# First expert block ahead of the loop, table products between its chunks, fp32 gather and biases

## The chip, the cores and the metric

The kernel runs on one core of a Trainium2 chip. The metric is the time of one execution on the device in microseconds, as the median of several runs. The engines are named as in the profile: PE is TensorE, DVE is VectorE, ACT is ScalarE, POOL is GpSimd, SP is SyncE, which issues the DMAs here.

## What is computed

One layer of a hybrid encoder on 256 tokens of width 1024 in fp32: a mixing part (differential attention and a Hyena convolution), and then the part that matters here, top-4-of-32 experts:

```python
logits = (tok @ router_w + router_b).astype(jnp.float32)
top_logit, top_e = lax.top_k(logits, TOP_K)
top_w = jax.nn.softmax(top_logit, axis=-1)
...
g = jnp.minimum(xb @ w_gate[e] + b_gate[e], SWIGLU_LIMIT)
u = jnp.clip(xb @ w_up[e] + b_up[e], -SWIGLU_LIMIT, SWIGLU_LIMIT)
a = (u + 1.0) * (g * jax.nn.sigmoid(SWIGLU_ALPHA * g))
return a @ w_down[e] + b_down[e]
...
out = jax.ops.segment_sum(y, slot_tok, num_segments=T + 1)[:T]
```

Each expert has three 1024x1024 fp32 matrices, 12 MB. Behind the experts come a gated embedding add and a final norm.

## The kernel before

The mixing part and the routing run once, straight through. VectorE and TensorE then turn the routing into tables: each expert with tokens gets blocks of up to 64 tokens; the tables say for each block its expert's place in the order of loading (`load16`, which becomes `loaded`), which third of the ring its weights lie in (`turn`), whether its expert's last block has at most 32 tokens (`narrow`), and at which position of which block each token stands (`posb`), with its weight (`wb`).

Weights come as chunks of 2 MB, six to an expert: gate, up, gate, up, down, down, each with half of the rows. The ring has nine chunk slots, so one expert and a half fit. SyncE issues the loads in this order, each as soon as TensorE has counted up `used` for the chunk that lay in the slot. The expert loads of the second expert from its fourth chunk on wait for the first chunk of the first expert's last block, and so on from expert to expert. Experts 0 and 1 are loaded ahead of the routing, so far as there is room. In this run 31 of the 32 experts have tokens; experts 0, 3, 8 and 10 have two blocks and one later expert has two wide ones, in all 36 blocks, 11 of them wide and 25 narrow.

All engines run a loop over blocks `b`, with the sequence on TensorE:

- `open_biases` (L931) or `open_biases_narrow` (L947): the biases of gate and up, picked by a product with `onehot`, open the sums;
- `gate_up` (L939), four chunks, 64 columns at a time on both halves of the array, or `gate_up_narrow` (L955), two pairs of chunks, 32 columns at a time on four quarters;
- `scatter` (L913) of the block before, into sums that stay open in PSUM over the loop;
- transposes of `selw` (L1017), `gather` of the next block's tokens for the first three of eight k (L903), transposes of the activation `act` (L1025, in a narrow block L1029), `gather` for the other five;
- `down` (L975) or `down_narrow` (L966).

VectorE has the clipping and products of the activation (L1411 to L1417, in a narrow block L1426 to L1432), and the selection `sel` for the next gather (L1392); ScalarE has the sigmoid and copies out of PSUM (`xg` at L587).

To pick tokens and biases exactly in bf16, the kernel splits them into three bf16 parts (`PARTS`): tokens by ScalarE's copies (L538) and POOL's subtractions (L412), biases, loaded three times, by POOL (L401). Each gather has thus 8 x 2 x 3 products of 64 columns, each bias a stationary side of 96 rows. Ahead of the loop TensorE has, in this order: positions and counts (L853 to L857), block counts (L860, L861), transposes (L864, L865), tables by block (L870 to L879), the first gather (L903), the sums opened with the down biases (`open_sums`, L895), the expert table (L885 to L889).

Of the kernel before, what the change touches and what calls it, by code (L numbers as in the profile page):

```python
# [16 lines left out]
BF16 = mybir.dt.bfloat16  # L17
I32 = mybir.dt.int32
ALU = mybir.AluOpType
# [29 lines left out]
PARTS = 3  # L49
# [12 lines left out]
for _name, _n in (("gmix", KD), ("gffn", KD), ("cw", 36), ("cb", 12), ("dskip", 4), ("gn", 4), ("subln", 1), ("b1", 1),  # L62
                  ("binner", 2), ("freq", 3), ("lq", 2), ("lk", 2), ("cf", TI), ("eps6", 1), ("eps5", 1),
                  ("first", 1), ("ident", P), ("rot", P), ("blk", P), ("tri", P), ("ones", P),
                  ("slot2", 2 * SLOTS), ("slot4", 4 * NARROW), ("blkno", NBT), ("blk64", NBT), ("tri32i", NE)):
    COLS[_name] = (sum(n for _, n in COLS.values()), _n)
# [7 lines left out]
def build(nc, a, out):  # L74
    with ExitStack() as ctx:
# [10 lines left out]
        small = sb("small", [P, 256])  # L86
        rw = sb("rw", [P, KD, NE])
        rb = sb("rb", [P, NE])
        work = sb("work", [P, WORK])

# [60 lines left out]
        tok = place(0, 2048).rearrange("p (i d) -> p i d", i=TI)  # L151
        bias_in = place(2048, 2 * D, PARTS * NE)
# [30 lines left out]
        sel = tiny(160, SLOTS).bitcast(BF16).rearrange("p (i s) -> p i s", i=TI)  # L183
        rt = sb("rt", [P, 640 + 2 + NBT])
# [19 lines left out]
        oh3 = rts(574, (NBT + 1) // 2, PARTS * NE).bitcast(BF16)  # L204
        onehot = rts(604, SLOTS // 2, PARTS * NE).bitcast(BF16)
        round3, turn = rts(636, 1, NX), rts(637, 1, NX)
        first_slot = rts(639, 1, NE)
        few = rts(640, 1, NX)
        ohl = rts(641, NBT, NX)
        counts = rts(641 + NBT, 1, NE)  # L210
# [14 lines left out]
        def half(n, c):  # L225
# [12 lines left out]
        names = ("V Y a aTe aTs aTt aTv cnt conv dT dTs df dout en eraw ers essq estd ew ex f1 fa fd fdif "  # L238
                 "fin fo fs fsq fstd fsum fsum2 g gate gm gsig gx gxs h2 h2T h2Ts h2Tv hi hres hsq hstd kim "
                 "kims kr kre kres lam lame lamp lgt load16 mix mixa mixh nm1 nmx ny nys o onehot opened pb "  # L240
                 "pos pr prep proj projs pv pwT pwTs qr rawk rawq rest rotk rotq row rsa rsh sT sTs sc scat "
                 "sel sg sna snh split sqa sqh ssq start std tT tTs tab tabr tabv tok u uT uc ui ur used uts "
# [28 lines left out]
        def _(sp):  # L271
# [46 lines left out]
            sp.wait_ge(s["prep"], 2)  # L318
            sp.dma_start(bdn, a["b_down"][0]).then_inc(d_bdn, 16)
            sp.dma_start(gfin, a["g_final"].rearrange("(a n) -> a n", a=1).to_broadcast([P, D])).then_inc(d_tail, 16)  # L320
# [50 lines left out]
        def _(pool):  # L371
# [15 lines left out]
            split = [0]  # L387

            def then(ins):

                split[0] += 1
                ins.then_inc(s["split"], 1)
                pool.wait_ge(s["split"], split[0])

            pool.wait_ge(d_bias, 16 * 2 * PARTS)
            pool.wait_ge(s["pv"], 4)
            for n in (3, 2, 1):
                rows = slice(0, NE * n)  # L400
                m = pool.tensor_copy(bias3[rows], bias_in[rows])  # L401
                if n > 1:
                    then(m)
                    less = slice(0, NE * (n - 1))
                    then(pool.tensor_tensor(bias_in[less], bias_in[less], bias3[less], ALU.subtract))
                else:
                    m.then_inc(s["prep"], 1)
            for i in range(TI):
                for n in range(2):
                    pool.wait_ge(s["hi"], 2 * i + n + 1)  # L410
                    dst = tok[:, i] if n == 0 else tok3[2][:, i]
                    pool.tensor_tensor(dst, tok[:, i], tok3[n][:, i], ALU.subtract).then_inc(s["rest"], 1)  # L412

        @block.scalar
        def _(sc):
# [116 lines left out]
            def tok_part(i, n):  # L532

                if n == 0:
                    sc.wait_ge(s["tok"], i + 1)
                else:
                    sc.wait_ge(s["rest"], 2 * i + 1)
                sc.copy(tok3[n][:, i], tok[:, i]).then_inc(s["hi"], 1)  # L538


            for i in range(TI):
                sc.wait_ge(s["hres"], 2 * i + 2)
                sc.activation(tok3[0][:, i], h[:, i], ACT.Square, accum_out=ssq[:, i:i + 1]).then_inc(s["hsq"], 1)
# [3 lines left out]
                if i == 0:  # L547
                    tok_part(0, 0)

            tok_part(0, 1)  # L550
            tok_part(1, 0)
# [3 lines left out]
            tok_part(1, 1)  # L555
            sc.wait_ge(s["pwT"], 2)
            sc.copy(pwT[:, 1], ps[5][0:NE, 0:S]).then_inc(s["pwTs"], 1)

            sc.wait_ge(s["tabv"], 1)
            sc.activation(pwT[:, 0], ps[4][0:NE, 0:S], ACT.Identity, bias=first_slot).then_inc(s["pwTs"], 1)  # L560

# [1001 lines left out]
```

## Time and profile before

| | us |
|---|---|
| median of 3 runs | 1191.74 (1191.67 to 1194.68) |
| profiled execution | 1195.52 |
| its span in the trace | 1193.3 |

| engine | busy us | share of the span |
|---|---|---|
| PE | 969.7 | 81% |
| DVE | 256.8 | 22% |
| ACT | 258.0 | 22% |
| POOL | 33.6 | 3% |

The core moves 420.63 MB by DMA, at a mean of 352 GB/s. The chain that ended last is DMA by 45% and PE by 44%. The page cuts the span into 40 slices of 29.8 us; the first nine are the mixing part and the routing, the last two the tail. PE's high busy share is a mean over stretches in which it waits for weights and others in which the weights wait for it.

### The profile page before, as it was taken

The numbers are of one execution on the slowest core, as the hardware profiler recorded it, in microseconds if no ns is written. First come the engines' busy times: TensorE is split into PE (matmuls) and PEld (weight loads), VectorE is DVE, ScalarE is ACT, GpSimd is POOL, SyncE is SP. The second block draws the span as 40 slices with busy tenths as digits, with TensorE's granted clock in tenths as the row PEclk, the third lists the DMA queues.
The fourth block names the chain that finished last, engine by engine and source line by source line (L and its number), as shares of the span: only waits on it lengthen the run. The fifth ranks groups of instructions, "written<-read, shape, count | busy, mean of one in ns | idle before, by whom it ended". The sixth has DMA issues, their size and how long they took to land.

```text
span 1193.3 us, 18841 instructions
## 1 busy us (share of the span) xinstructions
PE 969.7 (81%) x6682; PEld 440.6 (37%) x6683; DVE 256.8 (22%) x568; ACT 258.0 (22%) x393; POOL 33.6 (3%) x20
## 2 busy tenths in 40 slices
PE   6999876899898689999975677687666668999786
PEld 5667534334443233433422222233223223433232
DVE  2342776112121111211211111111111011111123
ACT  3113313012222111221221111111111112212133
POOL 0010333000000000000000000000000000000000
PEclk9999987699999899999998878798888889999898
DMA  9932345029999999999999999999999999999940
GB/s 352 331 143 82 115 163 211 36 109 431 427 409 431 429 428 428 414 430 382 431 427 428 428 429 427 428 429 429 427 428 429 430 427 428 428 430 427 425 176 35
DMA packets 40603, 420.63 MB, mean 352 GB/s; under 512 B 4936, under 2 KB 6249, under 8 KB 16777
## 3 DMA queue, kind: packets, MB, share of 16 engines
q1 hardware_dynamic: 40584, 420.37, 84.4%
q8 instruction: 13, 0.21, 0.1%
q14 instruction: 6, 0.04, 0.0%
HBM read 419.31 MB, written 1.05 MB: 352 GB/s over the span
## 4 chain that ended last, share of the span: by engine, by line
DMA 45%; PE 44%; DVE 6%; issue 3%; ACT 1%; SPq 0%; DVEq 0%; ACTq 0%
DMA ring<-in_w_up 45%; PE bank L939 9%; PE bank L955 6%; PE bank L651 6%; PE bank L975 5%; PE bank L966 2%; PE bank L1095 2%; PE bank L903 2%; PE bank L811 2%; PE bank L913 1%; PE bank L645 1%; PE bank L1054 1%; DVE ring L1248 1%; PE bank L700 1%; PE bank L895 1%
## 5 line engine op out<-in xcount | busy, mean ns | idle before, releaser
L955 PE MATMUL bank<-ring,work 128*32 128x512 f32 x1600 | 227.7, 723 | 108.2 <-DMA ring<-in_w_up 105.3
L955 PEld LDWEIGHTS bank<-ring,work 128*32 128x32 f32 x1600 | 74.7, 129 | 245.3 <-issue 244.2
L939 PE MATMUL bank<-ring,work 128*64 128x512 f32 x704 | 156.7, 599 | 9.0 <-DMA ring<-in_w_up 5.0
L1426 DVE TENSOR_SCALAR work<-bank 64x512 f32<-64x512 f32 x25 | 17.1, 683 | 466.9 <-PE bank L955 466.9
L966 PE MATMUL bank<-ring,work 128*32 128x512 f32 x800 | 94.4, 614 | 8.6 <-issue 8.0
L939 PEld LDWEIGHTS bank<-ring,work 128*64 128x64 f32 x704 | 51.1, 138 | 109.2 <-issue 90.8
L581 ACT ACTIVATE work<-work 64x512 f32<-64x512 f32 x25 | 15.8, 633 | 338.3 <-DVE work L1427 338.3
L975 PE MATMUL bank<-ring,work 128*64 128x512 f32 x352 | 78.0, 595 | 4.3 <-issue 3.9
L651 PE MATMUL bank<-ring 128*128 128x256 f32 x320 | 74.0, 391 | 1.0 <-DVE ring L1131 1.0
L903 PE MATMUL bank<-small,work 128*128 128x64 bf16 x1776 | 72.2, 199 | 0.2 <-DVE small L1370 0.2
L913 PE MATMUL bank<-work 64*128 64x512 f32 x288 | 71.5, 615 | 0.0
L903 PEld LDWEIGHTS bank<-small,work 128*128 128x128 bf16 x1776 | 69.3, 118 | 2.1 <-DVE small L1370 0.4
L651 PEld LDWEIGHTS bank<-ring 128*128 128x128 f32 x320 | 61.9, 196 | 13.6 <-issue 3.8
L1411 DVE TENSOR_SCALAR work<-bank 128x512 f32<-128x512 f32 x11 | 7.6, 692 | 223.8 <-PE bank L939 223.8
L589 ACT COPY work<-bank 128x512 f32<-128x512 f32 x36 | 21.1, 586 | 142.7 <-PE bank L966 76.2
L966 PEld LDWEIGHTS bank<-ring,work 128*32 128x32 f32 x800 | 25.0, 112 | 58.1 <-issue 58.1
L587 ACT ACT_TABLE_LOAD x36 | 46.2, 1283 | 0.6
L574 ACT ACTIVATE work<-work 128x512 f32<-128x512 f32 x11 | 6.9, 630 | 168.6 <-DVE work L1411 168.6
L975 PEld LDWEIGHTS bank<-ring,work 128*64 128x64 f32 x352 | 25.1, 137 | 48.7 <-issue 48.4
L913 PEld LDWEIGHTS bank<-work 64*128 64x128 f32 x288 | 24.8, 186 | 47.3 <-issue 47.3
L581 ACT ACT_TABLE_LOAD x25 | 32.1, 1283 | 19.2 <-issue 19.2
L947 PE MATMUL bank<-work,rt 96*32 96x512 bf16 x100 | 10.0, 388 | 23.9 <-issue 23.6
(264 smaller groups left out, 739.3 us busy)
## 6 DMA issues: line engine op xcount, KB each, us to landing
ring<-in_w_gate SPq DMA_DIRECT2D x62, 2048.0 KB, 28.8
ring<-in_w_up SPq DMA_DIRECT2D x62, 2048.0 KB, 29.2
ring<-in_w_down SPq DMA_DIRECT2D x62, 2048.0 KB, 29.2
ring<-in_w_in SPq DMA_DIRECT2D x6, 2048.0 KB, 14.8
ring<-in_w_out SPq DMA_DIRECT2D x1, 4096.0 KB, 12.6
ring<-in_w_ple_gate SPq DMA_DIRECT2D x2, 2048.0 KB, 32.8
h<-in_x SPq DMA_DIRECT2D x2, 512.0 KB, 4.5
ring<-in_dft SPq DMA_DIRECT2D x4, 256.0 KB, 11.8
```

What stands on the lines that cost most here:

```text
L581: sc.activation(sg[0:SLOTS], g[0:SLOTS], ACT.Sigmoid, scale=ALPHA).then_inc(s["sg"], 1)
L587: sc.copy(xg, ps[6][:]).then_inc(s["gxs"], 1)
L589: sc.copy(y, ps[7][:]).then_inc(s["ye"], CHUNKS)
L651: m = pe.matmul(half(6 + b, c), win[grp][:, k, at:at + P], aT[:, k], start=k == 0, stop=k == KD - 1)
L811: m = pe.matmul(ps[(0, 2, 6, 7)[n]][:], mixT[:, k, P * (n // 2):P * (n // 2) + P], wout[:, k, 512 * (n % 2):512 * (n % 2) + 512], start=k ...
L903: m = pe.matmul(ps[6][:, SLOTS * k:SLOTS * k + SLOTS], tok3[n][:, i, 512 * (k // 4) + k % 4:512 * (k // 4) + 512:4], sel[:, i], start=i + ...
L913: m = pe.matmul(ps[2 * i + hh][:], selT[r, P * i:P * i + P], y[r, :], start=False, stop=False, skip_group_check=True)
L939: m = pe.matmul(ps[bk][64 * hh:64 * hh + 64, :], xg[:, SLOTS * k:SLOTS * k + SLOTS], w[:, j, 512 * hh:512 * hh + 512], start=False, stop=k ...
L955: m = pe.matmul(ps[4][NARROW * q:NARROW * q + NARROW, :], xg[:, SLOTS * k:SLOTS * k + NARROW], (wg, wu)[q // 2][:, j, 512 * (q % 2):512 * ...
L966: m = pe.matmul(ps[7][NARROW * q:NARROW * q + NARROW, :], actT[:, at:at + NARROW], w[:, j, 512 * hh:512 * hh + 512], start=c == 4 and j < ...
L975: m = pe.matmul(ps[7][64 * hh:64 * hh + 64, :], actT[:, at:at + SLOTS], w[:, j, 512 * hh:512 * hh + 512], start=c == 4 and j == 0, stop=c ...
L1095: m = pe.matmul(ps[n][:], hT[:, k, P * i:P * i + P], wpg[k // 4][:, k % 4, 512 * hh:512 * hh + 512], start=k == 0, stop=k == KD - 1)
```

## The change

- Tokens and biases are no longer split. `tok` is fp32 and stands in another place; `sel`, `onehot` and `bias` are fp32; a gather has 8 x 2 products instead of 8 x 2 x 3, and the stationary side of a bias product has 32 rows instead of 96. The three pairs of bias loads are one pair. ScalarE's four copies, POOL's four subtractions and its splitting of biases go.
- Of the positions, those in expert 0 are turned at once into the first `sel` (three VectorE operations), so the first gather stands right behind the positions, ahead of the block counts.
- Block 0's biases and gate and up stand ahead of the loop. Between its four chunks stand the tables by block, the block table, the expert table and the last row of it. `open_sums` follows.
- The loop begins with the scatter; at its end stand the biases and gate and up of block b + 1, under a condition and behind three table loads of their own.
- The loads of the down biases and of the last norm's gain are issued earlier. The count of blocks per expert is one operation with `full` instead of three comparisons.

```diff
-PARTS = 3
...
-        tok3 = [place(at, D).bitcast(BF16).rearrange("p (i d) -> p i d", i=TI) for at in (4096, 5120, 6144)]
-        bias3 = place(9216, D, PARTS * NE).bitcast(BF16)
...
-            for n in range(PARTS):
-                rows = bias_in[NE * n:NE * n + NE]
-                sp.dma_start(rows[:, 0:D], a["b_gate"][0]).then_inc(d_bias, 16)
-                sp.dma_start(rows[:, D:2 * D], a["b_up"][0]).then_inc(d_bias, 16)
+            sp.dma_start(bias[:, 0:D], a["b_gate"][0]).then_inc(d_bias, 16)
+            sp.dma_start(bias[:, D:2 * D], a["b_up"][0]).then_inc(d_bias, 16)
...
-            for i in range(TI):
-                for n in range(2):
-                    pool.wait_ge(s["hi"], 2 * i + n + 1)
-                    dst = tok[:, i] if n == 0 else tok3[2][:, i]
-                    pool.tensor_tensor(dst, tok[:, i], tok3[n][:, i], ALU.subtract).then_inc(s["rest"], 1)
...
                 for k in ks:
+                    at = 512 * (k // 4)
                     for i in range(TI):
-                        for n in range(PARTS):
-                            m = pe.matmul(ps[6][:, SLOTS * k:SLOTS * k + SLOTS], tok3[n][:, i, 512 * (k // 4) + k % 4:512 * (k // 4) + 512:4],
-                                          sel[:, i], start=i + n == 0, stop=i * n == (TI - 1) * (PARTS - 1))
+                        m = pe.matmul(ps[6][:, SLOTS * k:SLOTS * k + SLOTS], tok[:, i, at + k % 4:at + 512:4],
+                                      sel[:, i], start=i == 0, stop=i == TI - 1)
...
-                        pe.matmul(ps[bk][64 * hh:64 * hh + 64, :], onehot, bias3[:, at:at + 512], start=True, stop=False)
+                        pe.matmul(ps[bk][64 * hh:64 * hh + 64, :], onehot, bias[:, at:at + 512], start=True, stop=False)
...
+            positions()
+            pe.wait_ge(s["sel"], 1)
+            pe.wait_ge(s["tok"], 2)
+            gather()
+            block_counts()
+
+            pe.wait_ge(s["gxs"], 1)
+            pe.wait_ge(s["onehot"], 1)
+            pe.wait_ge(d_bias, 32)
+            open_biases()
+            for c, between in enumerate((by_block, block_table, expert_table, loads_before)):
+                pe.wait_ge(d_w[c], 16)
+                gate_up(c, wslot[slot_of(0, c)])
+                between()
+            pe.wait_ge(s["tabr"], 4)
+            for n in range(4):
+                open_sums(n)
...
+                            with pe.If(b * CHUNKS + 1 <= blocks):
+                                loaded_ = pe.value_load(table[0:1, bass.ds(b + (TB + 1), 1)], min_val=0, max_val=16 * NX)
+                                turn_n = pe.value_load(table[0:1, bass.ds(b + (TR + 1), 1)], min_val=0, max_val=2)
+                                narrow_n = pe.value_load(table[0:1, bass.ds(b + (TN + 1), 1)], min_val=0, max_val=1)
+                                pe.wait_ge(s["gxs"], b + 2)
+                                pe.wait_ge(s["onehot"], b + 2)
+                                with pe.If(narrow_n <= 0):
+                                    open_biases()
...
+            dve.wait_ge(s["pos"], 1)
+            before = ps[0][:, 0:2 * NE].rearrange("p (i e) -> p i e", i=TI)
+            link(dve.scalar_tensor_tensor(first_pos, before[:, :, 0], FAR, gt[:, :, 0], ALU.add, ALU.mult))
+            for i in range(TI):
+                m = dve.tensor_scalar(sel[:, i], mat("slot2")[:, 0:SLOTS], first_pos[:, i:i + 1], -FAR,
+                                      ALU.subtract, ALU.is_equal)
+            m.then_inc(s["sel"], 1)
```

TensorE behind the positions, up to the first gate and up. Before (L857 the counts, L864 and L865 the transposes, L870 to L879 the tables by block, L903 the gather, L895 the opened sums):

```order
L857 MATMUL bank<-cols,rt 32x1 x2
...
L865 MATMUL bank<-cols,rt 32x128
L870 MATMUL bank<-rt,pwT 128x55
...
L877 MATMUL bank<-rt 1x55 x3
L879 MATMUL bank<-rt,cols 32x55 x3
L903 MATMUL bank<-small,work 128x64 x48
L895 MATMUL bank<-work,pwT 128x512 x4
L885 MATMUL bank<-cols,rt 1x33 x2
```

The same place now (L813 the counts, L870 the gather, L890 the biases, L898 a chunk of gate and up, L832 to L856 the tables, L862 the opened sums):

```order
L813 MATMUL bank<-cols,rt 32x1 x2
L870 MATMUL bank<-small,work 128x64 x16
L819 MATMUL bank<-rt,cols 33x2
...
L890 MATMUL bank<-bias,rt 64x512 x4
L898 MATMUL bank<-ring,work 64x512 x8
L832 MATMUL bank<-rt,pwT 128x55
...
L898 MATMUL bank<-ring,work 64x512 x8
L842 MATMUL bank<-rt 1x55 x3
...
L856 MATMUL bank<-small,rt 1x33
L862 MATMUL bank<-work,pwT 128x512 x4
```

The gather has moved from behind the tables by block to right behind the counts, and the tables stand between chunks of gate and up.

TensorE in the loop, behind down. Before (L966 a narrow down; L983 is the loop's edge, and behind the loop's last rows the next iteration begins with the table loads at L987 and the biases at L931):

```order
L966 MATMUL bank<-ring,work 32x512 x16
L1045 UNCONDITIONAL_BRANCH
L1043 UNCONDITIONAL_BRANCH
L983 ISA
L983 COMPARE_AND_BRANCH
L982 UNCONDITIONAL_BRANCH
```

The same place now (L925 a narrow down, L1005 to L1007 the table loads for the next block, L890 its biases):

```order
L925 MATMUL bank<-ring,work 32x512 x16
L999 UNCONDITIONAL_BRANCH
L997 UNCONDITIONAL_BRANCH
L1004 REGISTER_ALU
L1004 COMPARE_AND_BRANCH
L1005 ISA
L1005 TENSOR_LOAD table
L1005 ISA x2
...
L1010 COMPARE_AND_BRANCH
L890 MATMUL bank<-bias,rt 64x512 x4
```

The loop's edge has moved from between down and the biases to behind gate and up, and the three table loads stand there and behind down, at both.

## Rows read from the trace of the kernel before

**Rows 1.** Page, bytes moved: GB/s in 40 equal slices of the span.

```profile
GB/s 352 331 143 82 115 163 211 36 109 431 427 409 431 429 428 428 414 430 382 431 427 428 428 429 427 428 429 429 427 428 429 430 427 428 428 430 427 425 176 35
```

**Rows 2.** Timeline of SyncE's DMA issues: start us, us, engine, line, operation, tiles.

```profile
259.46 0.33 SPq L300 DMA_DIRECT2D ring<-in_w_up  x1
```

**Rows 3.** DMA issues (last: us to landing): 259.46, 348.56, 558.51, 577.58, 1026.88, 1046.23

```profile
ring<-in_w_up SPq DMA_DIRECT2D x1, 2048.0 KB, 8.0
...
ring<-in_w_up SPq DMA_DIRECT2D x1, 2048.0 KB, 10.2
...
ring<-in_w_up SPq DMA_DIRECT2D x1, 2048.0 KB, 7.7
...
ring<-in_w_up SPq DMA_DIRECT2D x1, 2048.0 KB, 8.2
...
ring<-in_w_up SPq DMA_DIRECT2D x1, 2048.0 KB, 9.3
...
ring<-in_w_up SPq DMA_DIRECT2D x1, 2048.0 KB, 9.6
```

**Rows 4.** TensorE's timeline, second wide block that waits (columns as in rows 2)

```profile
476.24 3.65 PE L939 MATMUL bank<-ring,work 128*64 128x512 f32 x16 [1.24 <-DMA ring<-in_w_up]
```

**Rows 5.** Windows: stretch, TensorE busy us, granted clock, DMA share, GB/s

```profile
218.00:222.00 4.00, 3.96 (x10) 0.50 0.00 0
...
230.00:234.00 4.00, 4.00 (x20) 0.89 0.00 0
```

**Rows 6.** VectorE's groups (busy, mean ns), then one POOL and one VectorE row of time

```profile
L1297 DVE TENSOR_SCALAR rt<-rt 128x32 f32<-128x32 f32 x2 | 3.1, 1532 | 0.0
...
L1296 DVE TENSOR_SCALAR_CACHE_REDUCE rt<-rt 128x32 f32<-128x32 f32 x2 | 0.5, 238 | 0.0
...
L1411 DVE TENSOR_SCALAR work<-bank 128x512 f32<-128x512 f32 x11 | 7.6, 692 | 223.8 <-PE bank L939 223.8
...
196.35 4.97 POOL L412 TENSOR_TENSOR work<-work 128x1024 bf16<-128x1024 f32 x2 [3.99 <-ACT work L538]
...
225.16 0.60 DVE L1407 TENSOR_SCALAR work<-cols,rt,wb 128x128 f32<-128x128 f32 x2 [2.25 <-issue]
```

**Rows 7.** TensorE's timeline from the last logits to block 0's gate and up

```profile
188.48 1.87 PE L833 MATMUL bank<-rw,work 128*128 128x32 f32 x16
190.18 1.96 PE L811 MATMUL bank<-ring 128*128 128x512 f32 x4
...
202.25 0.64 PE L853 MATMUL bank<-rt,cols 128*128 128x32 f32 x2 [3.47 <-DVE rt L1301]
...
226.68 1.07 PE L931 MATMUL bank<-work,rt 96*64 96x512 bf16 x4 [4.12 <-issue]
227.52 15.60 PE L939 MATMUL bank<-ring,work 128*64 128x512 f32 x64
```

**Rows 8.** TensorE's timeline: a narrow block, then part of a wide one

```profile
289.43 1.99 PE L913 MATMUL bank<-work 64*128 64x512 f32 x8
...
293.47 1.19 PE L903 MATMUL bank<-small,work 128*128 128x64 bf16 x30
294.99 3.64 PE L966 MATMUL bank<-ring,work 128*32 128x512 f32 x32 [0.33 <-issue]
299.92 0.40 PE L947 MATMUL bank<-work,rt 96*32 96x512 bf16 x4 [1.29 <-issue]
300.79 7.18 PE L955 MATMUL bank<-ring,work 128*32 128x512 f32 x64 [0.48 <-issue]
...
332.43 1.99 PE L913 MATMUL bank<-work 64*128 64x512 f32 x8
...
335.45 0.74 PE L1025 MATMUL bank<-cols,work 128*128 128x128 f32 x4
336.03 1.15 PE L903 MATMUL bank<-small,work 128*128 128x64 bf16 x30
337.31 7.09 PE L975 MATMUL bank<-ring,work 128*64 128x512 f32 x32
```

More of the change, by code:

```diff
@@ L89, in build @@
         work = sb("work", [P, WORK])
+        bias = sb("bias", [NE, 2 * D])
         def col(name, i=0, n=1, p=P):
@@ L203, in build @@
         posb = rts(464, 2 * NBT).rearrange("p (i b) -> p i b", i=TI)
[L204 to L210, printed above, removed]
+        onehot = rts(574, SLOTS, NE)
+        first_pos = rts(638, 2)
+        round3, turn = rts(640, 1, NX), rts(641, 1, NX)
+        first_slot = rts(642, 1, NE)
+        few = rts(643, 1, NX)
+        ohl = rts(644, NBT, NX)
+        counts = rts(644 + NBT, 1, NE)
+        over = rts(645 + NBT, 4, NE)
         pwT = sb("pwT", [NE, 2, S])
@@ L554, in _ @@
                 sc.activation(ew[:, i], lg[:, i], ACT.Exp, bias=nm1[:, i:i + 1]).then_inc(s["ew"], 1)
[L555 to L560, printed above, removed]
             sc.wait_ge(s["gx"], 1)
             sc.copy(xg, ps[6][:]).then_inc(s["gxs"], 1)
+            sc.wait_ge(s["pwT"], 2)
+            sc.copy(pwT[:, 1], ps[3][0:NE, 0:S]).then_inc(s["pwTs"], 1)
+            sc.wait_ge(s["tabv"], 1)
+            sc.activation(pwT[:, 0], ps[1][0:NE, 0:S], ACT.Identity, bias=first_slot).then_inc(s["pwTs"], 1)
             sc.wait_ge(s["tabr"], 2)
@@ L868, in _ @@
-            pe.wait_ge(s["pwTs"], 2)
-            for i in range(TI):
-                pe.matmul(ps[6][:, 64 + NBT * i:64 + NBT * i + NBT], pwT[:, 0, P * i:P * i + P], oh[0:NE],
-                          start=True, stop=True)
-                m = pe.matmul(ps[6][:, 192 + NBT * i:192 + NBT * i + NBT], pwT[:, 1, P * i:P * i + P], oh[0:NE],
-                              start=True, stop=True)
-            m.then_inc(s["pb"], 1)
-            pe.wait_ge(s["load16"], 2)
-            for n, (what, where) in enumerate(((load16, oh), (turn, oh), (few, ohl))):
-                pe.matmul(ps[4][0:1, 64 * n:64 * n + NBT], what, where, start=True, stop=True)
@@ L882, in expert_table, with block_table @@
+            def block_table():
+                pe.wait_ge(s["load16"], 2)
+                for n, (what, where) in enumerate(((load16, oh), (turn, oh), (few, ohl))):
+                    m = pe.matmul(ps[2][0:1, 64 * n:64 * n + NBT], what, where, start=True, stop=True)
+                m.then_inc(s["row"], 1)
             def expert_table():
+                pe.wait_ge(s["tabr"], 1)
                 for n, what in enumerate((load16, turn)):
@@ L1317, in _ @@
             dve.wait_ge(s["cnt"], 2)
+            dve.wait_ge(s["pos"], 1)
+            before = ps[0][:, 0:2 * NE].rearrange("p (i e) -> p i e", i=TI)
+            link(dve.scalar_tensor_tensor(first_pos, before[:, :, 0], FAR, gt[:, :, 0], ALU.add, ALU.mult))
+            for i in range(TI):
+                m = dve.tensor_scalar(sel[:, i], mat("slot2")[:, 0:SLOTS], first_pos[:, i:i + 1], -FAR,
+                                      ALU.subtract, ALU.is_equal)
+            m.then_inc(s["sel"], 1)
+            dve.wait_ge(s["total"], 1)
+            link(dve.tensor_copy(counts, ps[7][0:NE, 0:1]))
+            dve.tensor_scalar(nonempty, counts, 0.0, col("first", 0, 1, NE), ALU.is_gt, ALU.max)
+            dve.tensor_scalar(over, col("full", 0, 4, NE), counts, None, ALU.is_lt, ALU.add, accum_out=ne_
+                              ).then_inc(s["start"], 1)
+            link(dve.memset(few, 0.0))
             dve.wait_ge(s["ew"], 2)
```

173 lines of the change are left out of this document (66 added, 107 removed).

## The prediction

> **What bounds the kernel now.** Read the row of moved bytes by slices first [rows 1]: from slice 9 (about 268 us) the weight stream runs at some 430 GB/s nearly without a break, and before that it all but stops for two slices. The end of the program is therefore a sum of two things: when the stream starts again after the routing, and where it runs dry later. The list of SyncE's issues tells when it starts [rows 2]: the load at 259.46 waits for the first chunk of expert 0's second block, because only then is a slot of the ring free. From there every expert costs six loads of 4.9 us, 29.4 us in all, and TensorE has to free slots in time. Whether it does is read from the time to landing of single loads [rows 3]. The load at 259.46 finds an empty queue and lands after 8.0 us; the one at 558.51 after 7.7. A load that takes more had work ahead of it; the excess over about 7.8 is the margin that TensorE had. At 348.56 and 558.51, both behind the second block of an expert, there is none; at 577.58 it is 0.4, at 1026.88 1.5, at 1046.23 1.8 us. So three stretches are bound by TensorE, not by the stream: from 259 to 349, from 476 (where a chunk's landing last held TensorE, [rows 4]) to 559, and weakly from 1007 to 1080. Everywhere else TensorE waits for weights, and work added there costs nothing.
>
> **The start.** The clock view shows TensorE at half speed (0.50, the lower of 1.2 and 2.4 GHz) after the idle time around the counts, still so at 218 to 222, and back near 231, when block 0's gate and up were under way [rows 5]. I take the same for the new order until a few us into gate and up: the long biased sums at 214 to 221 kept the engine busy and did not bring the clock back.
>
> POOL's splitting goes, and with it a stall. The two records of L1297 mean 1.53 us where the like operation of L1296 means 0.24, and POOL was at a subtraction meanwhile [rows 6]. 2 x 1.3 = 2.6 us go, all in the chain to the counts, so the position products start at 199.6, not 202.25 [rows 7]. Three products and the three new VectorE operations take 2.5 us as far as can be read from their neighbours (1.5 from 202.25 on, 1.0 for three of 0.2 to 0.3 with their hand-overs), so the gather starts at 202.1.
>
> Its price is the disputed term. An fp32 product of few columns with a 128x128 stationary side is recorded twice and costs per record 1.87 / 16 = 0.117 us at full clock (L833, 32 columns, [rows 7]); with a stationary side read at a stride of four, like the new gather's, four records take 0.145 each with the start-up in it (L1025, from 335.45 to 336.03, [rows 8]), the upper bound; I take 0.117, which is from the longer row. 16 products are 32 records: 3.74 us at full clock, 7.5 at half, where 48 bf16 ones take 1.9 in a block (30 of them 1.19, [rows 8]). 202.1 + 7.5 = 209.6; counts and transposes 1.6, biases 8 records x 0.22 (L939's 3.65 / 16, [rows 4]) = 1.75, at half clock 3.5. Gate and up start at 214.7, not 227.52 [rows 7]: 12.8 us earlier.
>
> But the way from there to the load that restarts the stream grows. Before it was 259.46 - 227.52 = 31.9 us [rows 2, 7]. Now: four chunks 13.9 and the same 1.7 lost to the half clock (15.60 on record, [rows 7]); 2.4 for the table products between the chunks; then the table's last rows, VectorE's entry into the loop (2.2, L1407), its two selections (1.0) and four operations of 0.69 (L1411) with hand-overs, 7.2 together [rows 6]; transposes 0.5, the gather's second part 2.3, down 7.1 [rows 8], biases 1.75, one chunk 3.65. The four opened sums (3.6 at full clock) and TensorE's own loop entry (4.1, [rows 7]) lie beside VectorE's 7.2. The sum is 40.8, 8.9 more. **Start: 12.8 - 8.9 = 3.9 us gained.** Bounds: if the clock is back for gather and biases, another 5.4 (9.3 gained); if it stays down through the interleaved chunks, the gain is nil.
>
> **The loop.** Per block three things grow. (1) From the scatter to down: before 5.6 us in a narrow block (289.43 to 294.99) and 4.9 in a wide one (332.43 to 337.31) [rows 8]. Now 1.9 scatter + 0.3 + 12 records 1.4 + transposes 0.5 + 20 records 2.34 = 6.5; the waits for the activation and its copy that stood there are covered. Narrow +0.95, wide +1.6. (2) Biases: wide +1.3 (1.75 for 0.42, half of the 0.84 at half clock from 226.68 to 227.52, [rows 7]); narrow 8 records x 0.11 = 0.9 (L955, [rows 8]), which the 0.9 us of branches from 299.92 to 300.79 hide. (3) Three more table loads and the loop's edge now stand behind gate and up. TensorE's sequencer runs ahead of the engine by a number of queued products: behind a narrow down the engine sat 1.29 us at "issue" [rows 8], behind a wide one, whose products last twice as long, not. I price a new gap of 1.0 behind a narrow gate and up, none behind a wide one, and 0.3 back behind down, where the loop's edge is gone; bounds 0 and 1.6. By the kind of block and of the next: wide-narrow +2.0 (1.6 and 0.4), narrow-narrow +1.65, narrow-wide +2.5, wide-wide +2.9.
>
> First stretch (wide, narrow, narrow, wide, then a narrow): 2.0 + 1.65 + 2.5 + 2.0 = 8.15. There was no margin, so all of it shows, less 2.2, as the load at 348.56 took 10.2 us and one into an empty queue 8.0 [rows 3]: **+6.0**. Second (wide, narrow, narrow, wide, wide): 2.0 + 1.65 + 2.5 + 2.9 = **+9.1**, again without a margin; then the load at 577.58, behind one more wide block's down, 1.6 - 0.4 = **+1.2**. Third: 2.9 + 1.6 at the load of 1046.23, less 1.8 = **+2.7**. The last block is narrow and nothing covers it: 0.95 + 1.0 = **+2.0**. DVE, ACT and SP get no longer work; the four bias loads that go lie in a time with an idle queue and count nothing.
>
> Sum: -3.9 + 6.0 + 9.1 + 1.2 + 2.7 + 2.0 = +17.1 us. Against the profiled execution (1195.5, 3.8 above the median) 1212.6, and carried to the median **1208.8**. With all terms at their favourable ends (gather at 0.107 a record, no new gap, clock back early) it is about +2; at the other ends about +34.
>
> The Trainium skill has a rule for each side of the disputed price. "FP8 and Floating Point Precision", section "TensorE Precision Notes", says that true fp32 takes four passes through the array; 16 products would be 64 passes where 48 bf16 ones were, an estimate of 2.1 us for 1.6, and the sum by it would be near the first rival's. "TensorE: Matmul & The Clock Gate", section on Fast Weight Load, says that the fast load is on only for inputs that are not fp32; that speaks against this change, and L833's 0.117 against 0.04 a bf16 record agrees with it.
>
> **Rivals.** *The gather costs only its columns* (faster). A 128x512 fp32 record costs 1.96 / 4 = 0.49 us (L811, 190.18, [rows 7]), so 64 columns would be 0.06 and 32 records 1.9 us, as now. Then the loop pays 3.05 - 2.2 in the first stretch, 3.95 in the second, nothing at 577.58 and in the third, 1.0 at the end, and the start gains 3.9 and 4.8 more (3.7 ahead of block 0, 1.1 behind it): -8.7 + 0.85 + 3.95 + 1.0 = -2.9 us, 1188.8. It needs a record under about 0.07 us; for it speaks that stationary loads can overlap products, against it L833, whose 32 columns would take 0.03 and took 0.117. *The clock returns during the gather*: start gains 9.3, 1203.4; nothing in the trace shows a gather of fp32 at half clock. *The first block is not earlier*: the table work between the chunks holds it, or the clock stays down through it, 1213; for it speaks that the restart hangs on VectorE's table chain as before. *The stretches are hidden but the start is as I say* would give 1190; the missing margins at 348.56 and 558.51 speak against it.
>
> **Chances.** Forecast (1200 to 1216, with the sizes of gap and gather spread) 0.58; no earlier start, or larger gaps (1213 to 1226) 0.14; clock back early (1198 to 1204) 0.10; gather at column price (about 1189) 0.10; hidden stretches (1189 to 1195) 0.08. The range leaves out the column price and the upper end: 1192 to 1221. 0.3% is 3.6 us, about what a measurement of this kernel tells from no change: faster 0.07 (most of the column price's and little else), same 0.11, slower 0.82.
>
> **What the changed profile would show.** Right: gather records of about 0.12 us; block 0's gate and up from about 215; the restarting load at about 255.6; loads behind the second blocks of experts 3 and 10 into an empty queue, with dips in the row of moved bytes near slices 11 and 18; scatter to down 6.5 us. Wrong: those loads landing with several us of margin, gather records near 0.06 us, or a restart before 248.

## The result, and the profile after

The changed kernel takes **1313.3 us** (median of 4 runs, 1309.55 to 1314.26) against 1192.41 for the kernel before in the same session (4 runs, 1191.67 to 1194.68): 1.1005 times as long, 95% interval 1.0986 to 1.1024. Forecast were 1208.8 us and a range up to 1221. The direction was right, the size was not: 120.9 us came where 17.1 were forecast. The profiled execution took 1312.99 us, with a span of 1311.0.

The page of the changed kernel: busy time by engine, granted clock and bytes moved in 40 slices (now 32.8 us each), the chain that ended last by engine, and four of the costliest groups (busy us, mean ns of one):

```profile
PE 1222.4 (93%) x6228; PEld 637.7 (49%) x6229; DVE 244.9 (19%) x568; ACT 253.7 (19%) x389; POOL 10.4 (1%) x11
...
PEclk9999987878888888878887878788878888888878
...
GB/s 350 303 108 120 181 191 21 159 231 430 347 211 429 428 430 421 121 431 215 256 382 427 430 427 430 427 429 428 428 430 427 430 427 363 293 352 419 419 30 33
...
PE 62%; DMA 17%; issue 2%; DVE 0%; ACT 0%; DVEq 0%; ACTq 0%; SPq 0%
...
L870 PE MATMUL bank<-small,work 128*128 128x64 f32 x1184 | 288.3, 420 | 0.6 <-DVE small L1303 0.6
L870 PEld LDWEIGHTS bank<-small,work 128*128 128x128 f32 x1184 | 281.9, 328 | 2.8 <-DVE small L1303 0.7
...
L925 PE MATMUL bank<-ring,work 128*32 128x512 f32 x800 | 136.2, 842 | 0.0
...
L934 PE MATMUL bank<-ring,work 128*64 128x512 f32 x352 | 96.1, 708 | 0.0
```

TensorE is busy 93% of the span, up from 81, and the chain has gone over to it. The row of moved bytes [rows 1] has holes now: slices 10 to 11, 16, 18 to 20 and 33 to 35 are where the stream waits for a slot. The gather (L870) is the costliest group of all, at 288.3 / 1184 = 0.24 us a record (the mean of 420 ns is longer because records overlap). Beside the product itself stands its load of the stationary side (PEld): 281.9 us busy, nearly as long as the products.

The timeline of the changed kernel: start, us, engine, line, tiles, idle time ahead of it. First two VectorE products and the start, then a narrow block, then a wide one, then two issues of SyncE:

```profile
142.48 0.88 DVE L1227 SCALAR_TENSOR_TENSOR ring<-work,small 128x256 f32<-128x256 f32 x2
...
187.43 0.63 PE L809 MATMUL bank<-rt,cols 128*128 128x32 f32 x2 [1.91 <-DVE rt L1281]
...
189.79 7.73 PE L870 MATMUL bank<-small,work 128*128 128x64 f32 x32 [0.57 <-DVE small L1303]
...
202.41 6.49 PE L898 MATMUL bank<-ring,work 128*64 128x512 f32 x16
...
235.10 8.94 PE L934 MATMUL bank<-ring,work 128*64 128x512 f32 x32
...
249.53 0.33 SPq L299 DMA_DIRECT2D ring<-in_w_up  x1
...
265.85 3.78 PE L880 MATMUL bank<-work 64*128 64x512 f32 x8 [6.06 <-issue]
...
296.65 1.99 PE L880 MATMUL bank<-work 64*128 64x512 f32 x8 [1.06 <-issue]
...
298.84 2.91 PE L870 MATMUL bank<-small,work 128*128 128x64 f32 x12
...
302.30 4.93 PE L870 MATMUL bank<-small,work 128*128 128x64 f32 x20
307.15 5.30 PE L925 MATMUL bank<-ring,work 128*32 128x512 f32 x32
...
362.60 8.35 PE L934 MATMUL bank<-ring,work 128*64 128x512 f32 x32
...
375.56 0.33 SPq L344 DMA_DIRECT2D ring<-in_w_up  x1
...
631.92 0.33 SPq L344 DMA_DIRECT2D ring<-in_w_up  x1
```

- From 302.30 to 307.15 stand 20 gather records: 4.85 / 20 = **0.24 us a record**, where the forecast had 0.117. The 12 records ahead of them, from 298.84 to 301.68, take 2.84 / 12 = 0.24 as well. From the scatter to down pass 307.15 - 296.65 = 10.5 us, where before it was 5.6 [rows 8] and the forecast said 6.5.
- The down behind it takes 5.30 us (before 3.64, [rows 8]), in the wide block 8.35 (before 7.09).
- The load that was issued at 348.56 before is issued at 375.56. The one of 558.51 is issued at 631.92.

The second observation is the clock. Windows of the changed kernel, in the first gather and in that narrow block (stretch, us, busy time by engine, granted clock, DMA share, GB/s):

```profile
190.00:197.40 7.40, 7.40 (x32) 7.33 (x32) 1.78 (x17) 0.00 (x0) 0.00 (x0) 0.50 0.90 382
...
298.90:301.70 2.80, 2.80 (x14) 2.73 (x13) 0.00 (x0) 0.37 (x1) 0.00 (x0) 1.00 1.01 433
302.40:307.10 4.70, 4.70 (x20) 4.64 (x20) 0.00 (x0) 1.66 (x2) 0.00 (x0) 0.64 1.00 429
307.20:309.80 2.60, 2.60 (x17) 0.63 (x20) 0.93 (x4) 0.58 (x1) 0.00 (x0) 0.50 1.00 429
```

In the loop the first 12 records run at full clock (1.00, 2.4 GHz); in the following 20 it falls, and down begins at 0.50 (1.2 GHz). So the gather is paid twice, once itself and once in the down behind it.

What it does to the stream is read from the bytes moved in the window of 240 to 400 us, 40 slices of 4 us each:

```profile
GB/s 4 4 98 422 426 426 424 307 4 0 0 217 438 426 434 430 430 430 430 426 434 426 430 426 430 434 422 430 246 0 0 0 0 0 295 430 434 434 434 430
```

Slices 8 to 10 (272 to 284 us) and 29 to 33 (356 to 376 us) are empty: the queue waits for TensorE to free a slot.

### The profile page after: what moved, and what is told of

Its sections match the earlier page's. It is cut to its first block, busy times and chain, and to the rows that moved or that the text cites. A ratio compares the mean times of both kernels' runs of the same rounds, so it can differ in the third digit from the quotient of the medians.

```text
span 1311.0 us, 18401 instructions
## 1 busy us (share of the span) xinstructions
PE 1222.4 (93%) x6228; PEld 637.7 (49%) x6229; DVE 244.9 (19%) x568; ACT 253.7 (19%) x389; POOL 10.4 (1%) x11
## 4 chain that ended last, share of the span: by engine, by line
PE 62%; DMA 17%; issue 2%; DVE 0%; ACT 0%; DVEq 0%; ACTq 0%; SPq 0%
DMA ring<-in_w_up 17%; PE bank L870 16%; PE bank L898 11%; PE bank L914 9%; PE bank L934 7%; PE bank L925 7%; PE bank L880 4%; PE bank L1073 2%; PE bank L890 1%; PE bank L906 1%; PE bank L971 1%; PE bank L983 1%; PE bank L1032 1%; PE bank L979 0%; PE bank L862 0%
## 5 line engine op out<-in xcount | busy, mean ns | idle before, releaser
L870 PE MATMUL bank<-small,work 128*128 128x64 f32 x1184 | 288.3, 420 | 0.6 <-DVE small L1303 0.6
L870 PEld LDWEIGHTS bank<-small,work 128*128 128x128 f32 x1184 | 281.9, 328 | 2.8 <-DVE small L1303 0.7
L898 PE MATMUL bank<-ring,work 128*64 128x512 f32 x704 | 157.0, 603 | 0.0
L925 PE MATMUL bank<-ring,work 128*32 128x512 f32 x800 | 136.2, 842 | 0.0
L914 PEld LDWEIGHTS bank<-ring,work 128*32 128x32 f32 x1600 | 51.7, 112 | 154.0 <-issue 153.1
L880 PE MATMUL bank<-work 64*128 64x512 f32 x288 | 74.6, 637 | 30.8 <-issue 30.8
L898 PEld LDWEIGHTS bank<-ring,work 128*64 128x64 f32 x704 | 50.0, 139 | 104.4 <-issue 104.2
L934 PE MATMUL bank<-ring,work 128*64 128x512 f32 x352 | 96.1, 708 | 0.0
L1409 DVE TENSOR_SCALAR work<-bank 64x512 f32<-64x512 f32 x25 | 17.1, 682 | 362.1 <-PE bank L914 362.1
L925 PEld LDWEIGHTS bank<-ring,work 128*32 128x32 f32 x800 | 30.2, 149 | 86.2 <-issue 82.1
L543 ACT COPY work<-bank 128x512 f32<-128x512 f32 x36 | 21.1, 585 | 211.8 <-PE bank L925 122.2
L1404 DVE TENSOR_SCALAR work<-cols,rt,wb 128x128 f32<-128x128 f32 x50 | 15.1, 344 | 218.2 <-PE bank L870 218.2
L541 ACT COPY work<-bank 128x512 f32<-128x512 f32 x36 | 21.1, 585 | 109.7 <-PE bank L870 109.7
```

The costliest lines, as they stand in the source:

```text
L541: sc.copy(xg, ps[6][:]).then_inc(s["gxs"], 1)
L543: sc.copy(y, ps[7][:]).then_inc(s["ye"], CHUNKS)
L870: m = pe.matmul(ps[6][:, SLOTS * k:SLOTS * k + SLOTS], tok[:, i, at + k % 4:at + 512:4], sel[:, i], start=i == 0, stop=i == TI - 1)
L880: m = pe.matmul(ps[2 * i + hh][:], selT[r, P * i:P * i + P], y[r, :], start=False, stop=False, skip_group_check=True)
L898: m = pe.matmul(ps[bk][64 * hh:64 * hh + 64, :], xg[:, SLOTS * k:SLOTS * k + SLOTS], w[:, j, 512 * hh:512 * hh + 512], start=False, stop=k ...
L914: m = pe.matmul(ps[4][NARROW * q:NARROW * q + NARROW, :], xg[:, SLOTS * k:SLOTS * k + NARROW], (wg, wu)[q // 2][:, j, 512 * (q % 2):512 * ...
```

## The experiments

All times of SyncE's issues below are from each run's profiled execution. The four columns behind the median cut it at the restarting load, at the loads that were issued at 348.56 and 558.51 before, and at the end of the span.

| run | median us | restart | from there to the load of 348.56 | on to that of 558.51 | on to the end |
|---|---|---|---|---|---|
| before | 1192.4 to 1193.5 | 259.46 | 89.1 | 210.0 | 634.8 |
| changed | 1313.3 | 249.53 | 126.0 | 256.4 | 679.1 |
| e1 contiguous | 1218.75 | 248.61 | 104.3 | 220.1 | 643.9 |
| e4 stride 2 | 1215.89 | 246.78 | 104.9 | 218.1 | 644.0 |
| e3 before, fp32 gather | 1302.34 | 267.45 | 114.8 | 245.2 | 674.0 |
| e2 bf16 in the loop | 1197.07 | 243.80 | 100.0 | 211.8 | 637.5 |
| e5 gate and up at the loop's top | 1218.19 | 256.75 | 107.8 | 213.9 | 637.7 |
| e7 bf16 biases too | 1204.25 | 255.84 | 102.3 | 208.8 | 635.4 |
| e6 before, fp32 biases | 1195.27 | 251.22 | 91.5 | 211.5 | 636.2 |
| e8 before, bias split in pieces | 1183.02 | 246.73 | 89.1 | 209.4 | 634.8 |
| e9 all splits in pieces | 1182.39 | 245.37 | 89.1 | 208.2 | 635.6 |

**e1: the stationary side contiguous.** The changed kernel; the tokens are written in the order in which the gather reads them.

```diff
-                        m = pe.matmul(ps[6][...], tok[:, i, at + k % 4:at + 512:4],
+                        m = pe.matmul(ps[6][...], tok[:, i, P * k:P * k + P],
...
-                dve.scalar_tensor_tensor(tok[:, i], h[:, i], rstd[:, i:i + 1], gffn, ALU.mult, ALU.mult
+                for a in range(2):
+                    v = slice(512 * a, 512 * a + 512)
+                    m = dve.scalar_tensor_tensor(tok[:, i, v].rearrange("p (j q) -> p q j", j=4), ...
```

> The changed kernel, but its tokens are stored so that the 128 columns that one gather product takes as its stationary side lie side by side, not four elements apart. Theory 'stride': the 0.233 us a record of the changed kernel's gather come from reading an fp32 stationary side at a stride; a record falls to 0.107 to 0.12 us, a gather from 7.5 to some 3.6 us, the clock stays up in the loop, and the time is about 1203 us (the terms of the prediction with the start as it was measured). Rival 'fp32': any fp32 product with 64 moving columns costs 0.233 a record; the time stays near 1313.

Measured: 1218.75 us (1217.38 to 1220.92), ratio 1.0231, interval 1.0194 to 1.0268. Its timeline, the same narrow block, and the window of its gather:

```profile
264.31 3.79 PE L880 MATMUL bank<-work 64*128 64x512 f32 x8 [5.45 <-issue]
...
288.85 1.99 PE L880 MATMUL bank<-work 64*128 64x512 f32 x8 [1.07 <-issue]
...
293.05 2.44 PE L870 MATMUL bank<-small,work 128*128 128x64 f32 x20
295.42 3.64 PE L925 MATMUL bank<-ring,work 128*32 128x512 f32 x32
```

```profile
293.10:295.40 2.30, 2.30 (x21) 2.25 (x20) 0.00 (x0) 1.66 (x2) 0.00 (x0) 1.00 1.05 449
```

(295.42 - 293.05) / 20 = 0.118 us a record: the forecast's price within 0.001, with a contiguous stationary side. The clock stays at 1.00 in the gather, and down takes 3.64 us as before. 94.6 of the 120.9 us are the stride and what follows from it; the rest, 26.3 us, is open to the runs below. The record came as expected, the time did not: 1203 us were expected, and 9.2 of the 16 us above that are the first stretch (see "The stretches" below).

**e4: a stride of two elements.** As e1, with the stationary side `tok[:, i, 256 * (k // 2) + k % 2:256 * (k // 2) + 256:2]`.

> The changed kernel with the gather's stationary side at a stride of two elements instead of four (tokens stored in another order, four short operations instead of one per tile). If the price of a record grows with the stride it lies between 0.107 and 0.233, near 0.15 to 0.17, and the time near 1240; if any stride costs the full price, 0.233 and 1313; if only a stride of 16 bytes does, 0.11 and 1205.

Measured: 1215.89 us (one run). From its timeline:

```profile
291.27 2.57 PE L870 MATMUL bank<-small,work 128*128 128x64 f32 x20
293.77 3.64 PE L925 MATMUL bank<-ring,work 128*32 128x512 f32 x32
```

2.50 / 20 = 0.125 us a record. So the price steps between 8 and 16 bytes from element to element. The last of the three outcomes came, but the time expected with it, 1205 us, was missed by 11, as in e1. The bf16 gather of the kernel before also reads at a stride of four elements, 8 bytes, and has 1.28 / 30 = 0.043 us a record [rows 8].

**e3: the strided fp32 gather alone, in the kernel before.** Tokens unsplit, biases still in bf16, the old order.

```diff
-                        for n in range(PARTS):
-                            m = pe.matmul(ps[6][...], tok3[n][:, i, 512 * (k // 4) + k % 4:512 * (k // 4) + 512:4],
-                                          sel[:, i], start=i + n == 0, ...)
+                        m = pe.matmul(ps[6][...], tok[:, i, 512 * (k // 4) + k % 4:512 * (k // 4) + 512:4],
+                                      sel[:, i], start=i == 0, stop=i == TI - 1)
```

> The kernel before, with its order, its bf16 biases and their splitting, but tokens unsplit and gathered by fp32 products at a stride of four. Theory 'the gather costs it all': 36 blocks pay some 5.7 us each and the lower clock behind it, nearly everything shows since a narrow block then takes as long as its weights; 1290 to 1310 us. Rival 'the new order costs': at most 1230 us.

Measured: 1302.34 us (1301.05 to 1303.71), ratio 1.0927, interval 1.0890 to 1.0965. The page's group of its gather:

```profile
L892 PE MATMUL bank<-small,work 128*128 128x64 f32 x1184 | 288.7, 416 | 0.2 <-DVE small L1359 0.2
```

The same 288 us busy as in the changed kernel. The gather alone costs 1302.3 - 1193.5 = 109 us here, so one part of the change carries nearly all of the loss. The new order is not needed for it.

**e2: the new order, with bf16 gathers in the loop.** The first gather and the biases stay in fp32; behind the first gather ScalarE and POOL split the tokens into three parts.

```diff
-                            gather(range(AHEAD))
+                            pe.wait_ge(s["rest"], 4)
+                            gather3(range(AHEAD))
```

> The changed kernel with its order, its early first block and its fp32 biases, but the gathers inside the loop are made of three bf16 parts as before (the tokens are split by ScalarE and POOL behind the first gather). Theory 'the gather costs it all': the loop is as fast as before but for biases and gaps, the early start remains, about 1185 us. Rival 'the new order costs': the table loads and the loop's edge behind gate and up hold the loop; over 1210 us.

Measured: 1197.07 us (10 runs, 1194.13 to 1198.40), ratio 1.0036, interval 1.0020 to 1.0053: neither what the one nor what the other had said. The restart is 15.7 us earlier than before, and 10.9 of these are gone by the first cut. Its timeline and the sums of its waits (us in total, times, longest):

```profile
260.93 3.79 PE L906 MATMUL bank<-work 64*128 64x512 f32 x8 [6.87 <-issue]
```

```profile
PE bank L906 <- issue: 22.9, 21, 6.9
PE bank L932 <- issue: 13.8, 18, 1.1
```

TensorE sits 6.87 us at "issue" the first time it comes from gate and up over the loop's edge to the scatter. Against the kernel before of the same session e1 stands 25.3 us above and e2 3.6, so most of what e1 left goes with the fp32 products in the loop's gathers, contiguous or not.

**e5: the loop's edge moved back.** e2, with biases and gate and up at the top of the body under `b >= 1`, so that the table loads stand once.

```diff
                             with pe.If(b >= 1):
+                                pe.wait_ge(s["gxs"], b + 1)
+                                pe.wait_ge(s["onehot"], b + 1)
+                                with pe.If(narrow <= 0):
+                                    open_biases()
...
                                 pe.wait_ge(s["ye"], b * CHUNKS)
                                 scatter()
...
-                            with pe.If(b * CHUNKS + 1 <= blocks):
```

> The bf16 gathers of the run before it stay; block b+1's biases and gate and up move from the end of the loop's body to its beginning (skipped for block 0), so TensorE's products stand in the same order, and the loop's edge and the table loads stand once, behind down. Theory: the edge and the table loads behind gate and up cost 6.9 us behind block 1 and about 1.1 behind a narrow block, which eats the start's gain in the first stretch; without them the load of the fifth expert's fourth chunk is issued at 330 to 337 us instead of 343.8, the time is 1184 to 1191, and the idle time ahead of the scatter is under 0.5 us. Rival: the fp32 biases eat the gain (1.5 us for a wide block); then the time stays at 1194 to 1198.

Measured: 1218.19 us (6 runs), ratio 1.0205, interval 1.0181 to 1.0229: slower than e2, where 6 to 13 us less were expected. The theory fell. From the timeline and the waits of e5:

```profile
233.59 0.69 PE L1016 MATMUL bank<-cols,work 128*128 128x128 f32 x2 [6.62 <-issue]
...
274.65 0.43 PE L1016 MATMUL bank<-cols,work 128*128 128x128 f32 x2 [3.68 <-issue]
...
289.01 1.91 PE L932 MATMUL bank<-bias,rt 32*32 32x512 f32 x8 [3.43 <-issue]
```

```profile
PE bank L932 <- issue: 30.1, 22, 3.4
```

Long gaps stand in other places now, each where TensorE gets to a piece of the body, or on from it, for the first time, and the restart is 13 us later than in e2. Ahead of the narrow blocks' biases (L932) the 22 gaps sum to 30.1 us. That it is new code that has to be read fits the first passes, and the traces have a sign of it, the packets of kind "instruction" among the DMA queues. From the changed kernel, window of 240 to 400 us (packets, MB, share):

```profile
q8 instruction: 4, 0.07, 0.1%
q14 instruction: 1, 0.01, 0.0%
```

Two of these five fall in the gap of 6.06 us (259.79 to 265.85), and none at all from 278 to 1200 us, where the gaps of about 1 us stand. In e2 two fall in the gap of 6.87 us, in e5 one, two and one in those of 6.62, 3.68 and 3.43, and none from 289 to 1000. So the long first gaps go with instruction packets and the short later ones do not; that TensorE waited for these packets is not shown, as the rows name no engine and no run changed them. What the times show: leaving out one pair of loads and edges does not save their gaps, and the body with one condition more has larger ones.

**e7: e5 with bf16 biases in the loop,** split by POOL behind block 0's first chunk.

> As the run with gate and up at the loop's top, and the biases of the loop's blocks from three bf16 parts that POOL splits behind block 0's first chunk; only block 0 uses fp32 for tokens and biases. Theory: fp32 biases cost 1.5 us more in a wide block and about 0.1 in a narrow one, which shows where there is no margin (three to four wide blocks in each of two stretches): 2 to 8 us below the run with fp32 biases, 1180 to 1188. Rival: that time is hidden once the edge is gone: within 1.5 us of that run; a third outcome is that POOL's splitting holds VectorE's table chain at 210 to 225 us and gives the gain back (restart later than 247).

Measured: 1204.25 us (6 runs), ratio 1.0093, interval 1.0078 to 1.0108, 14 below e5. Against e5 the stretches are 5.5, 5.1 and 2.3 us shorter: 13 us go with the fp32 biases there, where e6 (below) has 5.3 for them; what else differs between the two bodies is open. The time is 16 us above its range of 1180 to 1188. The sign of the third outcome, a restart later than 247, is there too; from its timeline:

```profile
226.82 1.88 POOL L411 CAST work<-bias 64x2048 bf16<-64x2048 f32 x1
228.78 4.08 POOL L415 TENSOR_TENSOR bias<-bias,work 32x2048 f32<-32x2048 f32 x1
```

```profile
228.70 4.21 DVE L1426 TENSOR_SCALAR selb<-cols,rt 128x64 bf16<-128x64 f32 x2
```

The selection takes 0.41 us in a later block and 4.21 here, while POOL subtracts. But e5, where POOL splits no biases, restarts no earlier (256.75; here 255.84), so the late restart can't be put down to that splitting.

**e6: the kernel before with fp32 biases,** one pair of loads, no splitting on POOL.

```diff
-                        pe.matmul(ps[bk][64 * hh:64 * hh + 64, :], onehot, bias3[:, at:at + 512], start=True, stop=False)
+                        pe.matmul(ps[bk][64 * hh:64 * hh + 64, :], onehot, bias[:, at:at + 512], start=True, stop=False)
...
-            for n in (3, 2, 1):
-                rows = slice(0, NE * n)
-                m = pool.tensor_copy(bias3[rows], bias_in[rows])
```

> The kernel before, with its bf16 token parts and its order, but the biases kept in fp32 (one pair of loads, 32 rows) and without POOL's splitting of biases. Theory: that splitting held VectorE in the two products of L1248 (5.53 and 4.89 us where 0.88 is usual); without it the first position product starts about 8.7 us earlier, at 193 to 194.5, the load that restarts the stream at 250 to 252, and the time is 1186 to 1193, since the wide blocks' fp32 biases give 5 to 8 us back in the two stretches without margin. Rival: the changed kernel's earlier start came from its new order alone; then the restart stays at 258 to 260 and the time is 1194 to 1200.

Measured: 1195.27 us (12 runs), ratio 1.0026, interval 1.0011 to 1.0041. First the kernel before (its timeline), then e6:

```profile
145.01 5.53 DVE L1248 SCALAR_TENSOR_TENSOR ring<-work,small 128x256 f32<-128x256 f32 x2
...
153.83 4.89 DVE L1248 SCALAR_TENSOR_TENSOR ring<-work,small 128x256 f32<-128x256 f32 x2
```

```profile
146.13 4.12 POOL L405 TENSOR_TENSOR work<-work 64x2048 f32<-64x2048 f32 x1
```

```profile
142.35 0.88 DVE L1220 SCALAR_TENSOR_TENSOR ring<-work,small 128x256 f32<-128x256 f32 x2
...
251.22 0.33 SPq L298 DMA_DIRECT2D ring<-in_w_up  x1
...
310.23 1.93 PE L903 MATMUL bank<-bias,rt 32*64 32x512 f32 x8 [0.74 <-issue]
```

The stall is gone without the new order: the two pairs of products had cost 5.53 + 4.89 - 2 x 0.88 = 8.7 us too much while POOL split the biases. The restart is 8.2 us earlier, but 2.6 of that lie ahead of L1220, in the scatter between executions (below). The time missed its range of 1186 to 1193: the stretches give back 2.4 + 1.5 + 1.4 us, which is about what is left of the 8.2. A wide block's biases take 312.09 - 310.23 = 1.86 us instead of 0.45 (318.14 to 318.59 before).

**e8 and e9: the same splitting in pieces.** The kernel before, with POOL's five operations on the biases cut into eight of 256 columns (e8), and its four on the tokens into four as well (e9).

```diff
-                m = pool.tensor_copy(bias3[rows], bias_in[rows])
+                for cs in cuts:
+                    m = pool.tensor_copy(bias3[rows, cs], bias_in[rows, cs])
...
-                    then(pool.tensor_tensor(bias_in[less], bias_in[less], bias3[less], ALU.subtract))
+                    for cs in cuts:
+                        m = pool.tensor_tensor(bias_in[less, cs], bias_in[less, cs], bias3[less, cs], ALU.subtract)
+                    then(m)
```

> The kernel before, with POOL's five operations that split the biases each cut into eight of 256 columns; nothing else is changed. Theory: VectorE is held until the POOL operation in progress ends, so short ones hold it for at most about 0.5 us each; L1248 falls from 5.53 and 4.89 us to about 1.5 to 2, the restarting load comes 6 to 8 us earlier (251.5 to 253.5), the biases in the loop cost what they did, and the time is 1184 to 1189. Rival: VectorE is slowed for as long as POOL is at work, however it is cut; then L1248 stays above 4 us and the time within 2 us of 1192.8.

> As the run with the biases' splitting in pieces, and POOL's four subtractions of the tokens cut into four of 256 columns each too. Theory: the two records at 1.5 us of the like of L1297 fall to 0.3 to 0.8 us, another 1 to 2.5 us at the start: 1182 to 1188. Rival: the subtractions in pieces take longer and the first gather waits for them: no gain beside the run before it.

Measured: e8 1183.02 us (6 runs, 1182.24 to 1186.92), ratio **0.9924**, interval 0.9911 to 0.9938; e9 1182.39 us, 0.9918, interval 0.9898 to 0.9939. Both beat both kernels, the kernel before by 0.8%; between them nothing can be told. e8's timeline:

```profile
142.41 1.04 DVE L1253 SCALAR_TENSOR_TENSOR ring<-work,small 128x256 f32<-128x256 f32 x2
...
146.75 1.73 DVE L1253 SCALAR_TENSOR_TENSOR ring<-work,small 128x256 f32<-128x256 f32 x2
```

```profile
144.83 5.88 POOL L409 TENSOR_TENSOR work<-work 64x256 f32<-64x256 f32 x8
```

POOL works as long as before, and longer (5.88 us for 4.12), but VectorE is held for a piece at a time, not for an operation of 4 us. 8.7 - 1.0 = 7.7 us go at these products (1.04 + 1.73 - 2 x 0.88 = 1.0 is left), and since the loop is untouched, its three stretches are the old ones (89.1, 209.4, 634.8) and the gain reaches the end. The time is 1 us below its range of 1184 to 1189 and the restart 4.8 us ahead of its 251.5; 2.6 of that are the scatter named at e6. Of the median's 10.0 us, 2.3 are not followed to a row. In e9 the two records like L1297 fall to 0.44 and 0.63 us, as expected, from 1.27 and 1.03 in e8, but the operations behind them grow from about 0.2 to up to 0.6, which takes it back.

## Why the prediction was wrong

**What bounds the kernel: right.** The three stretches that the forecast called bound by TensorE are those where the changed kernel's queue runs dry, with the holes in the row of moved bytes.

**The step that failed: "I take 0.117, which is from the longer row".** The gather's record costs 0.24 us, twice that. The two rows it was bounded by were read as one kind: L833's 0.117 belongs to a contiguous stationary side, and e1 measures 0.118 for one. L1025, whose 0.145 was called the upper bound for the stride of four, was no bound: a transpose is one record per product, a gather's fp32 product two. It does load its stationary side, `act`, at a step of 16 bytes (the load has `act`'s shape, 64x128 in a narrow block), and yet took 0.145, against 0.27 / 2 = 0.135 for L1017's two contiguous ones (334.35 to 334.62 before). Why a transpose does not pay for the stride is open. The loop's gathers cost 32 x 0.12 = 3.9 us more each than forecast, some of it beside waits for weights. What the runs show in the step's place is a price of the gather's fp32 record by bytes of stride: 0.118 at 4 bytes, 0.125 at 8, 0.24 at 16. The Trainium skill has a rule for this that the prediction did not weigh: "Advanced Engine Details and Errata", section "SBUF Cachelines", says that the memory has lines of 16 bytes and that at least two hits on a line are needed to absorb its access latency. By that a stride of 16 bytes has one hit and pays, and strides of 4 and 8 do not; e1, e4 and the changed kernel agree, L1025's transposes do not, so the rule is not the whole of it.

**The clock in the loop: missed with it.** The forecast priced the loop at full clock. In the slow gathers it falls, to 0.50 behind them, and down grows on average by 136.2 / 25 - 3.64 = 1.8 us in a narrow block and by 96.1 / 11 - 7.09 = 1.6 in a wide one. In e1 it does not fall there.

**Scatter to down, 6.5 us:** 10.5 measured, and 295.42 - 288.85 = 6.6 in e1: the working was right, its price was not.

**Gaps and biases.** "1.0 behind a narrow gate/up": 1.06. "None behind a wide one": true of the later wide blocks, wrong the first time, 6.06 us, with the scatter behind it at half speed (3.78 us for 1.99). Biases +1.3 for a wide block: 1.86 - 0.45 = 1.4.

**The stretches.** Forecast +6.0, +9.1 and, for the rest, 1.2 + 2.7 + 2.0 = +5.9; measured +36.9, +46.4 and +44.3. With the forecast's own price, in e1, +15.2, +10.1 and +9.1: the second holds, the rest misses by 3.2 and the first by 9.2, in which stand the first-pass gap (5.45) and the half clock behind it.

**Sums.** As written, the terms of the way to the restart add up to 40.5, not 40.8, and a narrow block ahead of a wide one to 0.95 + 1.0 - 0.3 + 1.3 = 2.95, not 2.5. With both the forecast is +17.7, not +17.1, which changes nothing. The estimate of 2.1 us for 64 passes takes 0.033 us each, where the prediction's own row of bf16 records has 1.19 / 30 = 0.040 [rows 8]; by that row it is 2.5. Measured were 32 x 0.118 = 3.8 contiguous and 32 x 0.24 = 7.7 strided.

**The start: 3.9 forecast, 9.9 measured, by misses against each other.** The positions begin at 187.43, not 199.6, and gate and up at 202.41, not 214.7, since POOL's bias splitting had held L1248 for 8.7 us (its twin L1227 now takes 0.88); the forecast looked for such a stall at L1297 alone. Another 2.5 us are read as scatter between executions, though each kernel has one trace only: VectorE's first sum behind the 60 us mark comes at 65.7 to 66.0 in the profiles of before, e3 and e7, at 63.1 to 63.6 in all others, and e8 does just what before does up to there. On the rule behind it the Trainium skill, "SBUF — State Buffer", section "SBUF: two separate sides", says that VectorE and GpSimd share a pair of ports, an exclusive lock that is held for a whole instruction, by a VectorE instruction among others when it has two SBUF inputs and GpSimd's reads SBUF; L1248's 5.53 us beside POOL's 4.12, and 1.04 to 1.73 with short pieces, agree. From gate and up to the restart it took 47.1 us, not 40.8. From the first transposes to down it was 235.10 - 226.42 = 8.7 where 2.8 stood in the sum: the gather's first part, which the sum had beside VectorE's work, lay on the path. Down took 8.9 for 7.1, the four chunks with the tables 19.0 for 18.0, against VectorE's 7.2, which were 5.1.

**Rivals.** The gather at the price of its columns and the hidden stretches are out. "The clock returns during the gather" is out: it is 0.50 in it (190.00 to 197.40), and down at 235.10 still takes 8.94 us. "The first block is not earlier" is out, it was 25 us earlier.

## What to carry to other kernels

A record's price is to be taken from a row with the same type, the same number of records per product and the same step in bytes of the loaded operand; with none such in the trace, the upper end of its range is open and the chance should say so. A slow small product costs twice where the clock falls behind it. Look for VectorE operations that take longer than their twins and ask what POOL runs at that moment: cutting the POOL operation into pieces took the median 10 us down, while no run with a part of the change was faster than the kernel before.

## Unexpected of the hardware

- In the gather an fp32 stationary side of 128x128 costs 0.118 us a record contiguous, 0.125 at every second element, 0.24 at every fourth; in a transpose every fourth costs no more than contiguous, within 0.01. At half clock the contiguous gather took (197.52 - 190.50) / 32 = 0.22 in the first gather, the strided one (197.45 - 189.79) / 32 = 0.24, as at full clock: the strided price does not follow TensorE's clock.
- VectorE's two products of 256 columns waited out POOL's running instruction (5.53 us for 0.88), and with POOL's work in pieces it did not, though POOL was busy longer.
- First passes through a loop's body cost TensorE gaps of 3.4 to 6.9 us at "issue" (6.06 in the changed kernel, 6.87 in e2, 6.62, 3.68 and 3.43 in e5). In each of them the DMA queues move one or two instruction packets, and none in the short gaps of later passes. Behind most of them the products run at half speed for a while (3.78 us for 1.99 in the changed kernel).
